# A hybrid decoder block on eight cores: the first stage's transposes move from TensorE to SyncE's DMA queue, and the gates' sums move between projections

## The chip, the cores and the metric

The kernel runs on all 8 cores of one Trainium2 chip, with no traffic between the cores. The time is the device time in microseconds of the slowest core for one execution. Before the change it is 2017.32 us, the median of 3 runs (2015.97 to 2018.75). Each core has TensorE (PE in the views), VectorE (DVE), ScalarE (ACT), GpSimd (POOL) and SyncE (SP), each with its own stream of instructions, and 16 DMA engines that serve the queues of all of them. An engine waits for another only by semaphores.

## The reference

For a residual stream x of 4 batches by 4096 tokens by 1024 channels, 16 learned meta tokens are put in front, and one layer is computed:

```
u      = rmsnorm(h, pre_norm_g)
proj   = u @ w_in            # cq 256, ckv 128, k_pe 32, z_mla 1024, fq fk fv 3 x 1024,
                             # f_logit 16, z_fox 1024, gate_a 1024, gate_b 1024
q      = rmsnorm(cq) @ w_uq  # 16 heads x (64 + 32 rotary)
kv     = rmsnorm(ckv) @ w_ukv
o_mla  = causal_attention(q, [k_nope, rope(k_pe)], v)
cum    = cumsum(log_sigmoid(f_logit + fox_forget_b))
o_fox  = causal_attention(fq, fk, fv, logit += cum[t] - cum[s])
y      = sig(gate_a) * W_a(o_mla * silu(z_mla)) + sig(gate_b) * W_b(o_fox * silu(z_fox))
out    = h + rmsnorm(y @ w_out, post_norm_g)     # meta tokens dropped
```

Matmuls run in bf16 with float32 sums; norms, rotary angles and gate sums are float32.

## The kernel before

Two cores share a batch. Every core holds all keys of its batch and owns every second block of 128 queries: its input `xl` has NB = 33 token blocks, block 0 with the meta tokens, and the even blocks from 2 on (`own`) are those whose queries it computes, 2048 in all.

**First stage** (`*_preamble`, one function an engine). It walks 33 token blocks in TURNS = 39 turns, each engine with its own lag. SyncE loads a block of [128 tokens x 1024] float32 into one of five buffers (L1305). ScalarE squares and sums it (L755), GpSimd turns the sum into 1/rms by a power (L1133, L1135), VectorE multiplies with it and the gain and writes bf16 into one of two tiles `xn` (L876). TensorE transposes the tile in eight matmuls with the identity into PSUM (L531), ScalarE copies that to uT (L723), the transposed activations on which every projection works. TensorE then makes the latents of the block from uT and the weights WL: cq, ckv, k_pe and the gate logit, 432 columns, or 176 without cq where the block has no queries here (L498). They lie in one of two banks of PSUM. ScalarE squares them (L773, L774), GpSimd makes the factors (L1141, L1143), VectorE scales them into LT and copies k_pe and gate logit to KF48 (L914, L915, L836), TensorE transposes LT (L509), and VectorE copies the result (L836). Every four blocks GpSimd turns k_pe (L1119 to L1125), TensorE transposes that (L523), and SyncE saves it to DRAM (L1318), from where it is spread over the keys' rows once blocks 0 to 23 and later all are saved (L1329). The tables of the queries' rotation are written to DRAM and read back once, in turn 13 (L1309, L1314). Some projections of the first head pair (`early`) are woven in.

**Attention.** `attention_plan` makes one list for all engines: 16 units (8 pairs of heads, MLA and FoX in turn), each with 72 groups of scores. For each group TensorE makes 1024 columns of scores (L628), ScalarE takes the exponential (L803), GpSimd masks diagonal blocks (L1216), and TensorE multiplies with the values three groups later (L645). Between the groups `place` puts projections of the next unit, as many columns as a budget allows, in PJ's two banks. In the first unit these items are the rest of the first pair's projections, then the gates' running sums (`cum` 0 to 16), then FoX keys, values, queries and gates. `cum` 0 is ScalarE's exp and ln of the gate logits (L796, L798), `cum` 1 VectorE's scan, `cum` 2 and 3 float32 matmuls with a triangle (L655, L656), after `cum` 3 VectorE splits the sums in three bf16 parts, and `cum` 4 to 16 are transposes (L661) whose rows VectorE copies to one of two tiles TKS and SyncE saves (L1348).

After attention come the branch matmuls and the output projection, which the change does not touch.

## Time and profile before

| | |
|---|---|
| median of 3 runs | 2017.32 us |
| the profiled execution | 2013.08 us |
| span of its slowest core | 2012.0 us |
| spans of the eight cores | 2004.9 to 2012.0 us |
| busy: PE / DVE / ACT / POOL | 1862.4 / 921.5 / 1339.6 / 464.9 us |
| chain that ended last | PE 78%, DVE 9%, issue 5%, ACT 4%, POOL 2%, DMA 2% |

The span runs from the first to the last instruction of the slowest core. Busy time is the sum of the instructions' durations. The chain is followed back from the last instruction, at each step to what released it. "Issue" is time in which nothing that the profile shows was waited for.

### The profile page before, as it was taken

To read this page: it belongs to the slowest core of one execution; us is meant where nothing else is said; L and a number is where in the kernel's file an instruction comes from. 1 tells how busy PE (TensorE), PEld (TensorE's weight loads), DVE (VectorE), ACT (ScalarE), POOL (GpSimd) and SP (SyncE) were. 2 spreads that over 40 slices of the span, in tenths; PEclk is the share of its full clock that TensorE was granted. 3 is DMA by queue.
4 is the path that set the end of the run, shared out by engine and by line. 5 is a ranking of instruction groups with operands and counts; after the bars stand their busy time and mean duration, and the time that the engine had idled before them with its cause. 6 is when DMAs were issued, how large, how long until landed. Compare 5 with 4: busy or idle time off the path is not lost.

```text
span 2012.0 us, 34435 instructions; the slowest of 8 cores (2004.9 to 2012.0 us)
## 1 busy us (share of the span) xinstructions
PE 1862.4 (93%) x11239; PEld 948.9 (47%) x11239; DVE 921.5 (46%) x1523; ACT 1339.6 (67%) x1569; POOL 464.9 (23%) x735
## 2 busy tenths in 40 slices
PE   3666999999999999999999999999999999899998
PEld 2443544454445444544554454445444544444443
DVE  5566435543643364446444633564355433222127
ACT  3784677777777777778777877777778776511123
POOL 4674112111211121111111111221121112112432
PEclk9897999999999999999999999999999999999999
DMA  5642001000110010000001000100010013065318
GB/s 157 166 113 38 25 4 30 17 7 6 27 18 6 6 27 18 6 14 19 17 9 25 9 15 9 25 14 12 6 29 9 7 44 83 3 139 104 54 23 292
DMA packets 47085, 82.07 MB, mean 41 GB/s; under 512 B 10816, under 2 KB 24640, under 8 KB 46720
## 3 DMA queue, kind: packets, MB, share of 16 engines
q1 hardware_dynamic: 32016, 56.43, 9.2%
q0 software_dynamic: 14896, 23.43, 7.8%
q8 instruction: 96, 1.57, 0.3%
q14 instruction: 77, 0.63, 0.1%
HBM read 85.17 MB, written 18.11 MB: 51 GB/s over the span
## 4 chain that ended last, share of the span: by engine, by line
PE 78%; DVE 9%; issue 5%; ACT 4%; POOL 2%; DMA 2%; SPq 0%; DVEq 0%; ACTq 0%; POOLq 0%
PE ST L628 20%; PE OP L645 20%; PE PJ L582 6%; PE PJ L577 5%; PE PJ L557 5%; DVE REGM L836 3%; PE PJ L586 3%; PE ST L692 2%; PE OP L690 2%; PE PJ L692 2%; PE ST L690 2%; ACT PTR L803 2%; PE PJ L498 1%; PE ST L707 1%; DVE SM L973 1%
## 5 line engine op out<-in xcount | busy, mean ns | idle before, releaser
L803 ACT ACTIVATE PTR<-ST 128x1024 bf16<-128x1024 f32 x1152 | 1150.4, 1024 | 391.2 <-PE ST L628 372.8
L836 DVE CAST REGF<-PJ 64x512 bf16<-64x512 f32 (+2 forms) x280 | 183.2, 654 | 454.3 <-PE PJ L582 183.8
L645 PE MATMUL OP<-PTR,REGF 128*128 128x512 bf16 (+3 forms) x1344 | 343.7, 348 | 11.4 <-POOL PTR L1216 8.9
L628 PE MATMUL ST<-REGM 128*128 128x512 bf16 (+3 forms) x1344 | 346.0, 351 | 8.5 <-ACT PTR L803 7.6
L628 PE MATMUL ST<-REGF 68*128 68x512 bf16 (+3 forms) x1344 | 344.2, 348 | 3.7 <-ACT PTR L803 0.7
L645 PE MATMUL OP<-PTR,REGM 128*128 128x512 bf16 (+3 forms) x1344 | 344.9, 350 | 2.3 <-DVE SM L981 2.3
L1216 POOL TENSOR_SCALAR_AFFINE_SELECT PTR<-PTR 128x128 bf16<-128x128 bf16 (+1 forms) x256 | 104.1, 407 | 739.8 <-ACT PTR L803 734.7
L645 PEld LDWEIGHTS OP<-PTR,REGF 128*128 128x128 bf16 x1344 | 124.1, 97 | 140.1 <-issue 18.9
L645 PEld LDWEIGHTS OP<-PTR,REGM 128*128 128x128 bf16 x1344 | 125.2, 98 | 130.3 <-issue 11.6
L628 PEld LDWEIGHTS ST<-REGF 68*128 68x128 bf16 x1344 | 118.2, 97 | 129.2 <-issue 35.9
L628 PEld LDWEIGHTS ST<-REGM 128*128 128x128 bf16 x1344 | 115.3, 98 | 126.7 <-issue 48.2
L836 DVE CAST REGM<-PJ 64x512 bf16<-64x512 f32 (+3 forms) x253 | 162.8, 653 | 22.5 <-PE PJ L571 14.0
L582 PEld LDWEIGHTS PJ<-WT,uT 128*128 128x128 bf16 x2112 | 131.1, 98 | 36.5
L582 PE MATMUL PJ<-WT,uT 128*128 128x128 bf16 x2112 | 145.1, 219 | 0.0
L1249 POOL TENSOR_TENSOR SM<-SM,REGM 64x512 bf16<-64x512 f32 x64 | 73.7, 1151 | 279.3 <-DVE SM L981 279.3
L577 PE MATMUL PJ<-uT,WT 128*128 128x512 bf16 (+1 forms) x576 | 136.7, 361 | 0.5 <-DVE REGF L836 0.5
L557 PE MATMUL PJ<-uT,WT 128*128 128x512 bf16 x488 | 128.7, 379 | 8.8 <-DVE REGM L836 8.8
L1249 POOL TENSOR_TENSOR SM<-SM,REGF 64x512 bf16<-64x512 f32 x64 | 73.6, 1151 | 251.9 <-DVE SM L981 222.5
L973 DVE STREAM_TRANSPOSE SM<-OP 64x512 f32<-64x512 f32 x128 | 91.2, 712 | 70.0 <-PE OP L645 67.9
L977 DVE STREAM_TRANSPOSE SM<-R 64x512 f32<-64x512 f32 x128 | 90.3, 706 | 13.5
L981 DVE TENSOR_TENSOR SM<-OP,SM 64x512 f32<-64x512 f32 x128 | 88.1, 688 | 17.8 <-DVE SM L977 11.1
L498 PE MATMUL PJ<-REGF,uT 128*128 128x176 bf16 (+1 forms) x264 | 50.5, 345 | 44.4 <-ACT uT L723 35.9
(168 smaller groups left out, 1628.9 us busy)
## 6 DMA issues: line engine op xcount, KB each, us to landing
REGF<-xl SPq DMA_DIRECT2D x33, 512.0 KB, 3.9
WT<-w_grp POOLq DMA_DIRECT2D x56, 256.0 KB, 6.5
og_rows<-SM SPq DMA_DIRECT2D x64, 128.0 KB, 1.7
REGM<-xl SPq DMA_DIRECT2D x16, 512.0 KB, 5.7
out<-REGF SPq DMA_DIRECT2D x22, 256.0 KB, 3.7
REGM<-og_rows SPq DMA_DIRECT2D x8, 512.0 KB, 9.3
REGF<-og_rows SPq DMA_DIRECT2D x8, 512.0 KB, 16.0
out<-SM SPq DMA_DIRECT2D x10, 256.0 KB, 3.1
```

What stands on the lines that cost most here:

```text
L557: t = te.matmul(out, lhsT=(WZM if p.mla else WF["z"])[:, c, :], rhs=urhs(c, p.i), start=(c == 0), stop=(c == 7))
L577: t = te.matmul(out[:, 0:tn], lhsT=WF["k"][:, c, :], rhs=uT[:, c, t0:t0 + tn], start=(c == 0), stop=(c == 7))
L582: t = te.matmul(out[:, j * 128:(j + 1) * 128], lhsT=uT[:, cc, blk * 128:(blk + 1) * 128], rhs=WF["v"][:, cc, :], start=(cc == 0), stop=(cc ...
L628: t = te.matmul(ST[s][:, bank, at:at + n], lhsT=key_block(G, blk)[0:rows, :], rhs=query_tile(G)[0:rows, G.M * 512 + off:(G.M + 1) * 512], ...
L645: t = te.matmul(OP[G.slot_o][:, off:512], lhsT=value_block(G, blk), rhs=PT[G.n % 4][:, c0:c0 + n], start=(G.first and j == 0), stop=(G.las ...
L803: ae.activation(out=PT[it.n % 4], in_=ST[it.n % 2][:, :, :].rearrange("p a b -> p (a b)"), func=AF.Exp, scale=float(MLA_SCALE if it.mla el ...
L836: ve.tensor_copy(out=out, in_=in_).then_inc(*dve_done.up(*event))
L973: ve.transpose(out=RT[drow, :], in_=OP[G.slot_o][drow, :]).then_inc(*dve_done.up(("rt0",) + key))
L977: ve.transpose(out=RT[drow, :].rearrange("p (b c) -> p b c", c=32), in_=R16[drow, :].unsqueeze(2).broadcast_to([64, 16, 32])).then_inc(*dv ...
L981: ve.tensor_tensor(out=TMP[orow, :], in0=OP[G.slot_o][orow, :], in1=RT[drow, :], op=ALU.mult).then_inc(*dve_done.up(("norm",) + key))
L1216: ge.affine_select(out=p, in_=p, pattern=[[0, len(at)], [1, 128]], compare_op=ALU.is_ge, fill=0.0, base=0, channel_multiplier=-1).then_inc ...
L1249: ge.tensor_tensor(out=OGS[slot][orow, :], in0=TMP[orow, :], in1=(SZM if it.mla else SZF)[orow, tok], op=ALU.mult).then_inc(*pool_done.up( ...
```

## The change

TensorE's transposes and ScalarE's copies of the token blocks go; SyncE issues one transposing DMA a block instead, from `xn` to uT, five turns behind the block's load. VectorE waits for that DMA before it writes an `xn` tile again. The latents of consecutive blocks lie in four banks instead of two. Lags grow by a turn, and the turns become items of the plan: turns 0 to 36 stand ahead of the first scores, turns 37, 38 and 39 each behind one of the first three score groups, with no filler placed until then. GpSimd loads WL once token block 0 has landed, in two parts, and fills the ones columns by a memset except for two blocks. The rest of the constants' loads are reordered. ScalarE's copies of early queries go to VectorE, and the early projections get other turns. In the first unit the steps `cum` 0 to 3 stand between the last projections of the first pair, the rest between FoX's keys and values, one each; TKS has four tiles.

```diff
-TURNS = NB + 6
-kps_turn = {b0 + n + 4: r for r, (b0, n) in enumerate(RUNS)}
+TURNS = NB + 7
+JOIN = NB + 3
+KPS_TURN = {b0 + n + 5: r for r, (b0, n) in enumerate(RUNS)}
...
-            early[8 * c + 14 + e] = proj(*it, early=True)
+            turn = (15 + e, 23 + e, 31 + (e // 2 if e < 4 else e - 2))[c]
+            early.setdefault(turn, []).append(proj(*it, early=True))
...
-                items += of_class(True, 0, 3, "kvqz") + [("latent_weights", 1)]
-                items += [("cum", k) for k in range(CUM_STEPS)]
-            for c in range(3):
-                items += of_class(False, pair, c, "kv")
+                k, kk, v, vv, q, z = of_class(True, 0, 3, "kvqz")
+                items += [("cum", 0), k, kk, ("cum", 1), v, vv, ("cum", 2), ("cum", 3), q, z, ("latent_weights", 1)]
+            first = [it for c in range(3) for it in of_class(False, pair, c, "kv")]
+            for e, it in enumerate(first):
+                items.append(it)
...
+    for i in range(JOIN + 1):
+        plan.append(("turn", i))
+    turn = JOIN + 1
...
+                if turn < TURNS:
+                    plan.append(("turn", turn))
+                    turn += 1
...
-    TKS = [view(REGF, 6400 + 1024 * i, [128, 512], BF16) for i in range(2)]
+    TKS = [view(REGF, at, [128, 512], BF16) for at in (6400, 7424, 14848, 15872)]
...
+    LB = [PJ[0][:, :], PJ[1][:, :], ST[0][:, 0, :], ST[1][:, 0, :]]
...
-        by_act = p.pair == 0 and p.mla and p.c < 3 and (p.kind == "k" or p.kind == "q" and u == p.uses[0][0])
+        by_act = p.pair == 0 and p.mla and p.c < 3 and p.kind == "k"
...
-            if 0 <= i - 2 < NB:
-                blk = i - 2
-                b = blk % 2
-                qt.wait_ge(wl_in, "all")
-                qt.wait_ge(act_done, ("ut", blk))
-                if blk >= 2:
-                    qt.wait_ge(dve_done, ("lat", blk - 2))
-                c0 = 0 if own(blk) else 256
-                for c in range(8):
-                    t = te.matmul(PJX[b][:, c0:432], lhsT=uT[:, c, blk * 128:(blk + 1) * 128], rhs=WL[:, c, c0:432], start=(c == 0), stop=(c == 7))
-                t.then_inc(*pe_done.up(("lat", blk)))
...
-            if 0 <= i - 1 < NB:
-                blk = i - 1
-                qt.wait_ge(dve_done, ("xn", blk))
-                if blk >= 2:
-                    qt.wait_ge(act_done, ("ut", blk - 2))
-                pjv = ST[blk % 2][:, 0, :].bitcast(BF16).rearrange("p (c t) -> p c t", c=8)
-                for c in range(8):
-                    t = te.transpose(out=pjv[:, c, :], in_=xn[blk % 2][:, c * 128:(c + 1) * 128], identity=ident_bf[:, :])
-                t.then_inc(*pe_done.up(("ut", blk)))
...
+        if 0 <= i - 2 < NB:
+            blk = i - 2
+            qt.wait_ge(wl_in[0], "all")
+            if own(blk):
+                qt.wait_ge(wl_in[1], "all")
+            qt.wait_ge(ut_in[blk % 2], blk)
+            if blk >= 4:
+                qt.wait_ge(dve_done, ("lat", blk - 4))
+            c0 = 0 if own(blk) else 256
+            for c in range(8):
+                t = te.matmul(LB[blk % 4][:, c0:432], lhsT=uT[:, c, blk * 128:(blk + 1) * 128], rhs=WL[:, c, c0:432], start=(c == 0), stop=(c == 7))
+            t.then_inc(*pe_done.up(("lat", blk)))
+            freed[(0, 1, "s0", "s1")[blk % 4]] = (dve_done, ("lat", blk))
...
-                qa.wait_ge(pe_done, ("ut", blk))
-                pjv = ST[blk % 2][:, 0, :].bitcast(BF16).rearrange("p (c t) -> p c t", c=8)
-                scalar_copy(uT[:, :, blk * 128:(blk + 1) * 128], pjv, ("ut", blk))
...
+                elif it.n == 3:
+                    qa.wait_ge(dve_done, ("lat", NB - 1))
+                    qa.wait_ge(pe_done, ("kps", 8))
+                else:
+                    qa.wait_ge(act_done, ("lsq", NB - 1))
...
+                qv.wait_ge(ut_in[blk % 2], blk - 2)
+            ve.scalar_tensor_tensor(out=xn[blk % 2], in0=xs[blk % 5], scalar=stat[:, blk * 8 + 2:blk * 8 + 3], in1=gpre_b,
+                                    op0=ALU.mult, op1=ALU.mult).then_inc(*dve_done.up(("xn", blk)))
...
+            if k >= 4:
+                qv.wait_ge(tk_saved[k % 4], k - 4)
+            vector_copy(TKS[k % 4][0:64, 0:nb * 128], PJX[b].bitcast(BF16)[0:64, 0:nb * 128], ("cum", u))
...
-        ge.dma_start(out=WL, in_=w_lat.rearrange("p (c n) -> p c n", c=8)).then_inc(*wl_in.up("all", 16))
...
+        for k, (c0, c1) in enumerate([(b0, min(b1, 2)), (max(b0, 2), b1)]):
+            if c0 >= c1:
+                continue
+            if k:
+                ge.memset(tile[:, c0:c1, 64:128], 2.0).then_inc(*pool_done.up(event))
+            else:
+                ge.tensor_scalar(out=tile[:, c0:c1, 64:128], in0=valid_t[:, c0:c1].unsqueeze(2).broadcast_to([128, c1 - c0, 64]), scalar1=2.0, scalar2=None,
+                                 op0=ALU.mult).then_inc(*pool_done.up((event, 0)))
...
+            w_lat_c = w_lat.rearrange("p (c n) -> p c n", c=8)
+            qg.wait_ge(x_in[0], 0)
+            for k, c in enumerate((slice(256, 432), slice(0, 256))):
+                ge.dma_start(out=WL[:, :, c], in_=w_lat_c[:, :, c]).then_inc(*wl_in[k].up("all", 16))
+            qg.wait_ge(consts_made, "all")
+        if i == 1:
+            qg.wait_ge(consts_in, "all")
+            pool_ones(VM, 0, NB, "vones_m")
...
+    def sync_turned(blk):
+
+        qs.wait_ge(dve_done, ("xn", blk))
+        se.dma_start_transpose(out=uT[:, :, blk * 128:(blk + 1) * 128], in_=xn[blk % 2]).then_inc(*ut_in[blk % 2].up(blk, 16))
...
+            if 0 <= i - 5 < NB:
+                sync_turned(i - 5)
+            if i == 14:
...
+                if i == b0 + n + 10:
...
```

SyncE's queue before, from the first constants to the fifteenth load (names: `xl` tokens, `SM` to `cs_rows` and back the rotary tables, `kpe_rows` the turned keys):

```order
L1305 DMA REGF<-xl 128x1024 x4
L1305 DMA REGF<-xl 128x1024 [waits dve_done,act_done] x9
L1309 DMA cs_rows<-SM 128x1x128 [waits act_done]
L1309 DMA cs_rows<-SM 128x1x128 x3
L1314 DMA REGM<-cs_rows 16x2048 [waits cs_rows_saved]
L1314 DMA REGM<-cs_rows 16x2048 x7
L1318 DMA kpe_rows<-SM 128x128 [waits dve_done]
L1305 DMA REGF<-xl 128x1024 [waits dve_done]
```

The same queue now, from the last pair before the rotary tables:

```order
L1328 DMA REGF<-xl 128x1024 [waits dve_done,act_done]
L1311 DMA_TRANSPOSE uT<-REGF 128x8x128
L1334 DMA cs_rows<-SM 128x1x128 [waits act_done]
L1334 DMA cs_rows<-SM 128x1x128 x3
L1339 DMA REGM<-cs_rows 16x2048 [waits cs_rows_saved]
L1339 DMA REGM<-cs_rows 16x2048 x7
L1343 DMA kpe_rows<-SM 128x128 [waits dve_done]
L1328 DMA REGF<-xl 128x1024 [waits dve_done,act_done]
L1311 DMA_TRANSPOSE uT<-REGF 128x8x128
```

Behind each load there now stands a transpose, so that what blocks the queue blocks uT. TensorE before, at the end of the first stage (L509, L523 transposes of latents and keys, L628 scores, L563 keys of the first pair):

```order
L509 MATMUL OP<-ident_bf,REGF 128x128
L557 MATMUL ST<-uT,WT 128x512 x8
L509 MATMUL OP<-ident_bf,REGF 128x128 x3
L523 MATMUL OP<-ident_bf,PTR 128x128
L523 MATMUL OP<-ident_bf,PTR 32x128
L628 MATMUL ST<-REGM 128x512 x2
L563 MATMUL PJ<-REGM,WT 128x512
L628 MATMUL ST<-REGM 128x512 x2
```

TensorE now at the same place (L514 and L542 are those transposes, L635 scores, L565 an early gate):

```order
L565 MATMUL ST<-uT,WT 128x512 x8
L514 MATMUL OP<-ident_bf,REGF 128x128 x4
L635 MATMUL ST<-REGM 128x512 x2
L514 MATMUL OP<-ident_bf,REGF 128x128 x3
L542 MATMUL OP<-ident_bf,PTR 128x128
L635 MATMUL ST<-REGM 128x512 x2
L542 MATMUL OP<-ident_bf,PTR 32x128
L635 MATMUL ST<-REGM 128x512 x2
L571 MATMUL PJ<-REGM,WT 128x512 x2
```

The last transposes of latents and keys moved behind the first scores. ScalarE before, from the first scores on (L803 exponentials, L745 a gate's tanh, L796 and L798 the forget gates):

```order
L803 ACTIVATE PTR<-ST 128x1024 [waits scores_done] x4
L803 ACTIVATE PTR<-ST 128x1024 [waits scores_done,values_done] x4
L745 ACTIVATE SM<-PJ 128x512 [waits proj_done,dve_done]
L796 ACTIVATE REGF<-FLh 128x528 [waits pool_done]
L798 ACTIVATE REGF<-REGF 128x528 [waits act_done]
```

ScalarE now (L810 exponentials, L798 and L800 the forget gates):

```order
L810 ACTIVATE PTR<-ST 128x1024 [waits scores_done,act_done]
L810 ACTIVATE PTR<-ST 128x1024 [waits scores_done] x2
L798 ACTIVATE REGF<-FLh 128x528 [waits pool_done]
L800 ACTIVATE REGF<-REGF 128x528 [waits act_done]
L810 ACTIVATE PTR<-ST 128x1024 [waits scores_done,dve_done,pe_done]
```

The forget gates moved from behind the eighth exponential to behind the third.

## Rows read from the trace of the kernel before

**Rows 1.** The page's table of engines: busy us, share, instructions.

```profile
PE 1862.4 (93%) x11239; PEld 948.9 (47%) x11239; DVE 921.5 (46%) x1523; ACT 1339.6 (67%) x1569; POOL 464.9 (23%) x735
```

**Rows 2.** Windows: length, then busy us by engine, clock, DMA share, GB/s.

```profile
46.64:155.43 108.79, 69.84 (x572) 46.26 (x573) 68.66 (x162) 82.04 (x188) 76.01 (x139) 0.89 0.50 135
155.43:165.32 9.89, 7.00 (x30) 2.98 (x30) 4.20 (x15) 2.52 (x7) 4.53 (x11) 0.80 0.01 3
165.00:232.00 67.00, 53.60 (x298) 25.98 (x299) 36.09 (x63) 37.57 (x39) 22.79 (x28) 0.85 0.26 46
```

**Rows 3.** Chain of waits to 240 us: start, length, what it ran on.

```profile
24.75 3.86 DMA WT<-w_uq
...
35.99 5.59 POOL REGM L1107
...
46.64 3.04 PE PJ L498 x8
...
155.43 3.04 PE PJ L498 x8
```

**Rows 4.** Waits from 20 to 155 us: total, times, longest.

```profile
PE PJ L498 <- ACT uT L723: 35.9, 26, 3.4
DVE REGF L876 <- POOL stat L1135: 25.9, 19, 4.0
```

**Rows 5.** Groups by line from 50 to 154 us: busy us, mean ns, idle before.

```profile
L876 DVE SCALAR_TENSOR_TENSOR REGF<-REGF,stat 128x1024 bf16<-128x1024 f32 x27 | 34.6, 1281 | 18.3 <-POOL stat L1135 17.8 <-PE ST L531 0.4
L1143 POOL TENSOR_TENSOR stat<-stat,mhalf 128x2 f32<-128x2 f32 (+1 forms) x27 | 28.9, 1071 | 4.0
L723 ACT ACTIVATE uT<-ST 128x1024 bf16<-128x1024 bf16 x27 | 27.6, 1023 | 7.1 <-PE ST L531 6.3
```

**Rows 6.** DMA issues: size, median us to landing; and SyncE's issue in ns.

```profile
REGF<-xl SPq DMA_DIRECT2D x33, 512.0 KB, 3.9
...
REGM<-cs_rows SPq DMA_DIRECT2D x8, 128.0 KB, 5.1
REGM<-kpe_rows SPq DMA_DIRECT2D x4, 192.0 KB, 4.2
...
kpe_rows<-SM SPq DMA_DIRECT2D x7, 32.0 KB, 1.7
...
L1305 SPq DMA_DIRECT2D REGF<-xl x33: 327/328/759, 2.9 to 133.4; - x33
```

**Rows 7.** Windows in which the rotary tables are read back.

```profile
70.00:72.00 2.00, 1.35 (x4) 0.59 (x5) 1.35 (x2) 1.43 (x3) 1.85 (x3) 0.64 1.02 135
72.00:74.00 2.00, 2.00 (x10) 1.13 (x9) 0.53 (x3) 0.16 (x1) 1.62 (x6) 0.50 0.96 123
```

**Rows 8.** Timeline of SyncE's queue: start, length, what it issued.

```profile
60.86 2.57 SPq L1309 DMA_DIRECT2D cs_rows<-SM  x4
64.99 3.56 SPq L1314 DMA_DIRECT2D REGM<-cs_rows  x8
...
141.46 2.04 SPq L1329 DMA_DIRECT2D REGM<-kpe_rows  x4
```

**Rows 9.** Timeline of the start: start, length, what, idle before and its releaser.

```profile
14.58 1.28 ACT L755 ACT_TABLE_LOAD   x1 [14.58 <-DMA REGF<-xl]
...
24.13 1.33 PE L498 MATMUL PJ<-REGF,uT 128*128 128x176 bf16 x8 [3.38 <-ACT uT L723]
```

**Rows 10.** Timeline around the gates' sums, on GpSimd and VectorE.

```profile
168.39 0.13 POOL L1162 MEMSET REGF<- 128x16 f32 x1
...
191.46 0.43 DVE L1036 TENSOR_SCALAR REGF<-REGF 128x528 f32<-128x528 f32 x1
...
198.26 0.50 DVE L1053 TENSOR_SCALAR REGF<-REGF 128x256 bf16<-128x256 f32 x1
```

**Rows 11.** Waits from 165 to 232 us.

```profile
PE PJ L661 <- DVE REGF L1053: 6.1, 1, 6.1
PE ST L628 <- ACT PTR L803: 4.1, 2, 2.9
```

342 lines of the change are left out of this document (166 added, 176 removed).

## The prediction

> **What bounds the kernel now.** I read the page's table of engines first [rows 1]: TensorE is busy for 1862.4 us, 93% of the span of 2012.0, so nearly all time after the first stage is TensorE's own work, and this change takes none of that away. What it can win lies where TensorE idles, so I cut the span into stretches [rows 2]: from 46.64 to 155.43 us (first stage) TensorE is busy 69.84 of 108.79 us; from 155.43 to the first attention scores at 165.32 it works through the tail; from 165 to 232 it is busy 53.60 of 67. Then the chain of waits [rows 3] gives the pace: the latent matmuls of token block 4 start at 46.64 and those of block 32 at 155.43, 28 blocks in 108.79 us, 3.885 us each. The table of waits [rows 4] says what makes the pace: TensorE's latent matmuls waited 35.9 us for ScalarE's copy of the transposed block and VectorE's normalisation 25.9 us for GpSimd's statistics. No engine is full; the groups by line [rows 5] and the stretch [rows 2] make 2.9 us of ScalarE, 2.7 of GpSimd and 2.5 of VectorE a block (82.04, 76.01 and 68.66 over 28). It is a ring of latencies: transpose, copy, latents, squares, and ScalarE runs three of its links in order.
>
> **The loop of a block after the change.** Gone are 8 transposing matmuls and the 1.02 us copy of uT on ScalarE (27 of 1023 ns in the stretch of [rows 5]). ScalarE falls to 2.9 - 1.0 = 1.9 us a block, so it is no longer near the bound; GpSimd stays at 2.7 and VectorE, with six query copies that come over from ScalarE, near 2.5. What comes in is a transposing DMA behind every token load on SyncE's queue. The order rows of SyncE show it: load of block b+5, then the transpose of block b. Only two xn tiles exist, and xn(b+2) waits for transpose b to land. So two blocks cost one turn of this ring: the normalisation 1.28 us [rows 5]; the token load issued before the transpose, 0.33 us of SyncE and 3.9 us to its landing [rows 6]; the transpose's own issue (taken as 0.33 us like the load's, unknown) and its own transfer, which no row shows. From below it is 256 KB at the rate of the token loads: those move 512 KB a block, and the 16 DMA engines are busy half of the time [rows 2], 0.50 x 3.885 = 1.9 us a block, so 0.95 us for half the bytes. From above, among rows of this trace, it is the rate of small rows: while the rotary table's copies were read back, full DMA engines moved 123 to 135 GB/s [rows 7], 2.0 us for 256 KB. The ring is then 1.28 + 0.33 + 3.9 + 0.33 + 0.95 = 6.8 us from below and 7.8 from above, 3.4 to 3.9 us a block; DMA work alone would be 1.9 + 0.95 = 2.85 to 3.9. A transfer of another kind could lie outside both ends, and a transpose is another kind; I take 3.5 us a block, nearest to the lower end, because its source rows are 2 KB and not the 256 to 512 bytes of [rows 7]. A gain of 28 x 0.385 = 10.8 us.
>
> The Trainium skill speaks of this twice, in two directions. "Advanced Engine Details and Errata", section "X-Bar Transpose (TRN2)", says that such transposes run as fast as plain DMAs, at 350 to 400 GB/s; by it the transfer is an estimated 0.7 us and the block 3.3. No run here shows it yet.
>
> **Start and end of the first stage.** Before, the first latents started at 24.13 us [rows 9] and block 4's at 46.64: the chain holds 5.59 us of GpSimd filling the ones columns and 3.86 us of waiting for w_uq there [rows 3]. The fill becomes a small tensor_scalar and a memset and moves ahead of the data, so it holds nobody up even at its old length, and 22.5 us for four blocks becomes 4 x 3.5 + 3.9 = 17.9. The first latents I leave at 24 us: the weights now start behind token block 0, which helps block 0 (ScalarE waited for it until 14.58 us [rows 9]), but the first transpose is queued behind six token loads and the gain row. Gain 4.6 us. Against it, SyncE now carries the transposes past two long pieces of work. At turn 14 it writes and reads the rotary tables, from 60.86 to 68.55 us [rows 8], 7.7 us in which no transpose goes out; one transpose is in flight, 3.5 us of cover, so it costs 4.2. At turn 34 it waits 1.7 us for saved rows [rows 6] and issues four reads in 2.04 us [rows 8], and their 768 KB (4.2 us to landing) lie in the queue ahead of the last three transposes: about 4.5 us. Before, both were off the path, since the token loads ran five blocks ahead.
>
> **The join.** From the latents of block 32 to the first scores were 9.89 us [rows 2]. The last three turns now stand one behind each of the first three score groups (order rows of TensorE), and four latent banks take VectorE's emptying off TensorE. I halve it: gain 5 us; nothing if the first scores wait for the rotary rows, which now land late (bound from below 0, from above 7).
>
> **The gates' sums.** Between 165 and 232 us TensorE idles 13.4 us [rows 2]; the named waits are 6.1 us for VectorE's split of the sums and 4.1 us for exponentials that stood behind the gate's two table loads, the rest is small [rows 11]. VectorE's chain runs from 191.46 to 198.76 us [rows 10], 7.3 us, and TensorE's next instruction but two needed it. Now query and gate projections lie between, whose banks are free until VectorE's query copies: some 5 of 7.3 us are covered, and four row buffers end VectorE's waits for saved rows, which reached TensorE as part of the rest. Gain 7 us. The price: the gate's exp and ln now stand in ScalarE's order behind the third exponential, and wait for GpSimd's SEG, which before was ready at 168.5, 13 us after block 32's latents [rows 10]. Scores that begin 5 us after those latents would run into it: 3.5 us (0 if GpSimd is quick, 6 if not). Net gain 3.5. Later bias rows and FoX copies have slack of tens of microseconds.
>
> **Sum.** -10.8 - 4.6 + 4.2 + 4.5 - 5 - 3.5 = -15.2 us. The profiled execution took 2013.1 us, 1.1 more than its span, and comes out at 1997.9; the median of the runs shown is 2017.3, 4.2 above the profiled one, so the forecast is 2002.1, said as 2002. Every 0.1 us of a block is 3.2 us of the total (32 blocks), so the change breaks even at 3.5 + 15.2/32 = 4.0 us a block.
>
> **Rivals.**
> A, the forecast: the two-tile ring sets a pace near 3.5 us, 2002 us, its own range 1991 to 2012. Chance 0.42.
> B, the transposes are nearly free and GpSimd becomes the bound at its 2.7 us plus gaps, about 3.0 us a block. For it: GpSimd's power for the latents took 1.07 us on average [rows 5], once a block, beside a second power, the sums with epsilon and the keys' rotation, so its 2.7 us don't shrink. Against it: the ring above already holds 3.9 us of a load's landing. Gain 16 us more, 1986. Chance 0.21.
> C, the transpose moves like small rows, 2.0 us of all DMA engines, and DMA becomes the bound at 3.9 to 4.0 us: 2015 to 2018, within 0.2% of before (4 us, about what a measurement of this kernel can tell). Chance 0.10.
> D, slower: the transposing DMA is no bandwidth matter but a serial one, block upon block of 128 x 128, and holds the queue or SyncE. The deciding point is a pace over 4.0 us. Nothing in the trace excludes it, because no DMA of it moves 2-byte elements; for it speaks that a plain 128 KB read of 16 partitions took 5.1 us to land against 3.9 for a 512 KB token load [rows 6], so shape already outweighs bytes here. If 256 KB cost twice such a read's landing less its fixed part (1.7 us, a small save [rows 6]), 6.8 us, then a block costs 1.9 + 6.8 = 8.7 us and the kernel 2002 + 32 x 5.2 = 2168 us; a mild form, 4.4 us a block, gives 2031. Chance 0.27, a third of it mild.
> The Trainium skill's page "VectorE: DVE Perf Modes", section "The three transpose paths", gives 1309 ns for a 128 x 128 bf16 transpose by DMA against 390 ns on TensorE; were the eight of a block done one after another, an estimate by that page is 10.5 us a block, which lies with D. The trace before shows nothing of the kind on the DMA's side.
> That the gates' new order gains nothing is inside A's range (3.5 us).
>
> **How the numbers follow.** The range leaves out the severe half of D (0.17) and a sliver of B: 1982 to 2045. Faster by over 0.2%: A and B and a little of C, 0.65; within 0.2%: most of C, 0.08; slower: D, 0.27.
>
> **What would show it.** Step by step in the changed profile: the starts of the latent matmuls, 3.5 us apart (3.0 in B, 4 in C, over 4.4 in D), with the wait ahead of them named as the DMA of uT, and VectorE's normalisation waiting for the same; the transposes' time from issue to landing, near 5 to 6 us behind a load, and SyncE's issue near 0.33 us; two holes in the row of latents, around turns 14 and 34; first scores near 160 us; TensorE's idle time in the 67 us after them down from 13.4 to under 10, with ScalarE waiting for GpSimd once, early. I am wrong if SyncE's issue itself takes microseconds, or if the first stage ends after 165 us.

## The result: slower by 0.83%, and the profile after

The changed kernel takes 2033.51 us (median of five runs, 2029.9 to 2245.89) against 2017.32 (2014.0 to 2018.75); the ratio is 1.0083, 95% interval 1.007 to 1.0097. The forecast was 2002 and faster. The time lies inside the range, the sign is wrong. Some executions of any kernel here run slower, with the cores of one die at a lower granted clock (2245.89 is one); the ratios and intervals leave them out.

The page of the changed kernel: the engines' busy time, the DMA packets, and the hardware queue with packets, MB and share of 16 engines' span.

```profile
PE 1839.0 (91%) x10771; PEld 935.5 (46%) x10975; DVE 920.3 (45%) x1529; ACT 1306.2 (64%) x1530; POOL 459.3 (23%) x738
...
DMA packets 83867, 90.69 MB, mean 45 GB/s; under 512 B 46704, under 2 KB 61552, under 8 KB 83504
...
q1 hardware_dynamic: 66864, 65.09, 12.1%
```

The same two lines of the page before:

```profile
DMA packets 47085, 82.07 MB, mean 41 GB/s; under 512 B 10816, under 2 KB 24640, under 8 KB 46720
...
q1 hardware_dynamic: 32016, 56.43, 9.2%
```

ScalarE lost 33 us of work, as 33 copies of 1.02 us make. TensorE's 23 us less [rows 1] don't measure its work: the page has 10975 weight loads and only 10771 matmuls, so some 200 matmul records are missing. What came in on the hardware queue is 8.66 MB in 34,848 packets: 1,056 a block, by size in the trace 1,024 of 256 bytes, which make the 256 KB, and 32 of 4 bytes. The queue's time went from 0.092 x 2012.0 = 185 us to 0.121 x 2028.9 = 245, so each of the 33 transposes added about 1.8 us of all 16 engines (143 GB/s). Summed by size over the trace, some 1.4 us of it are the 256-byte packets themselves (22 ns each from 24 to 175 us); the rest is the token loads' 4,096-byte packets, which took 257 ns each where they had taken 211.

Windows of the changed kernel (length, then busy us by engine, granted clock, DMA share, GB/s), and below them three of the kernel before:

```profile
24.00:64.00 40.00, 19.10 (x97) 11.51 (x98) 22.61 (x47) 16.45 (x46) 23.29 (x41) 0.79 1.06 211
64.00:78.00 14.00, 0.34 (x5) 0.17 (x3) 2.45 (x7) 1.52 (x4) 5.44 (x12) 0.54 0.88 158
84.00:104.00 20.00, 13.08 (x70) 7.57 (x72) 12.48 (x32) 12.13 (x33) 13.85 (x27) 0.74 0.97 206
104.00:165.00 61.00, 33.58 (x191) 19.49 (x192) 38.98 (x89) 27.30 (x78) 36.69 (x71) 0.75 0.73 164
```

```profile
24.00:64.00 40.00, 22.40 (x148) 14.70 (x149) 27.12 (x45) 22.88 (x50) 29.43 (x44) 0.95 0.48 140
64.00:78.00 14.00, 9.09 (x70) 5.90 (x67) 6.87 (x18) 9.08 (x22) 8.80 (x18) 0.77 0.91 198
84.00:104.00 20.00, 12.41 (x94) 8.36 (x94) 12.59 (x32) 14.63 (x35) 12.71 (x25) 0.83 0.44 134
```

The DMA engines, half idle before, are now at 0.88 to 1.06 up to 104 us and at 0.73 behind it (the share adds up the packets' times; above 1 they overlap). From 64 to 78 us TensorE does 0.34 us of work where it did 9.09 (0.3 to 1.6 on the eight cores, 7.3 to 9.6 before). The waits say the same, on TensorE, VectorE and GpSimd (24 to 175 us: total, times, longest), where [rows 4] named ScalarE's copy and GpSimd's statistics:

```profile
PE PJ L526 <- DMA uT<-REGF: 51.0, 14, 27.6
POOL stat L1160 <- ACT PTR L780: 48.2, 12, 11.7
PE ST L526 <- DMA uT<-REGF: 39.8, 9, 13.7
DVE REGF L879 <- DMA uT<-REGF: 33.7, 12, 10.8
POOL WT L1207 <- DMA WT<-w_uq: 4.8, 1, 4.8
```

Now the transposing DMA by itself, all 33 of them (duration on SyncE in ns, min/median/max, and from issue to landing), against the 328 ns of a load [rows 6]:

```profile
L1311 SPq DMA_TRANSPOSE uT<-REGF x33: 1232/1237/6030, 12.3 to 161.6; - x33
...
DMA to landing us min/median/max: 2.7/5.3/15.2
```

**Where it ran as forecast.** The chain of waits of the changed kernel (start, length, what) shows the two-tile ring:

```profile
42.83 1.30 DVE REGF L879
44.24 0.33 SPq L1328
44.62 4.93 DMA uT<-REGF
49.64 1.29 DVE REGF L879
...
56.51 1.30 DVE REGF L879
```

Normalisation, load's issue, transpose, next normalisation of that tile: 6.81 and 6.87 us for two blocks, the lower end of the 6.8 to 7.8 forecast. The load's landing is inside: the load issued at 44.24 landed at 48.60, and the transpose 0.94 us behind it, at 49.54. That is 3.4 us a block, where the kernel before took 4.0 for the same blocks (5 to 11) and 3.885 on average.

**Where it did not.** SyncE's queue in the timeline, at the start and at the rotary tables (start, length, what it issued):

```profile
12.30 6.03 SPq L1311 DMA_TRANSPOSE uT<-REGF  x1
...
59.64 2.61 SPq L1334 DMA_DIRECT2D cs_rows<-SM  x4
65.38 3.59 SPq L1339 DMA_DIRECT2D REGM<-cs_rows  x8
...
72.42 4.47 SPq L1311 DMA_TRANSPOSE uT<-REGF  x1
```

An issue of the transpose takes 1.24 us for most blocks; the four longest, 3.4 to 6.0 us, stand behind bursts of other transfers. I read that as the queue's backlog reaching the issuing engine. The second hole, at turn 34, is in the chain: block 29's latents start at 151.23 us and block 30's at 160.33.

At 92 us, and mostly from 110 us on, the chain leaves the two-tile ring (start, length, what; block 22's latents to block 26's):

```profile
124.89 3.04 PE ST L526 x8
...
128.46 0.60 ACT REGM L731
...
130.96 0.73 POOL stat L1162
...
133.76 1.20 DVE REGF L879
...
135.47 5.31 DMA uT<-REGF
...
140.91 2.91 PE ST L526 x8
```

It runs through latents, an early projection and ScalarE's copy of it, the squares, GpSimd's factors, VectorE's scaling and copies ahead of the next normalisation, and the transposing DMA: 16.0 us for four blocks, 4.0 each, where the kernel before took 15.3 for the same four. Here the DMA's 5.3 us stand in a second, longer ring, and the change gains nothing.

A table from the timelines of the slowest cores: the start of the normalisation of every block (33 of them), as time taken by groups of blocks. The forecast's column is its 3.5 us a block with its two holes; "small copy" is an experiment below.

| blocks | before | forecast | changed | small copy |
|---|---|---|---|---|
| 4 to 5 | 3.1 | 3.5 | 8.3 | 9.4 |
| 5 to 11 | 24.1 | 21.0 | 21.1 | 20.3 |
| 11 to 12 (rotary tables) | 4.5 | 7.7 | 14.0 | 12.9 |
| 12 to 20 | 31.4 | 28.0 | 29.8 | 27.5 |
| 20 to 30 | 36.8 | 35.0 | 42.9 | 39.9 |
| 30 to 32 | 8.4 | 11.5 | 9.6 | 8.2 |
| sum | 108.2 | 106.7 | 125.7 | 118.2 |

The kernel before started block 4 at 42.82 us and the changed one at 34.57. The lead was 6.1 us at block 11 (70.05 against 63.94); it turned into 3.4 us behind at block 12 and 9.3 behind at block 32 (151.04 against 160.29). The 8.3 us of block 5 are GpSimd's statistics behind its wait for w_uq (4.8 us in the waits above), which moved from turn 1 to turn 4 and was not removed; before, that hole lay between blocks 3 and 4.

By the starts of the latent matmuls, in which the forecast was made, the changed kernel took 122.6 us from block 4 to block 32 where the forecast's terms make 106.7. Too many are 2.9 us at block 5, 6.8 at block 10 (the tables), 2.1 from 10 to 20, 4.6 from 20 to 29 and 1.1 at block 30 (turn 34); 1.7 are too few elsewhere.

**The marks.** Medians over the eight cores of the profiled executions: first latents, end of block 32's latents, first scores, first scores of the second unit (the first FoX unit), and the difference of the last two, which is unit 0's length. All experiments stand in it. How finely it can be read is seen from four nearly equal kernels (changed, plain copy, three tiles, block-major): unit 0's lengths lie within 1.6 us, the first scores within 3.8. The experiments were timed beside the kernel before, and the changed kernel was not timed again; three of these four, at 2031.3 to 2031.4 us, are the nearer measure for whole times, and a difference of 2 us on the whole says nothing.

| kernel | first latents | end | scores | unit 1 | unit 0's length |
|---|---|---|---|---|---|
| before | 22.9 | 158.0 | 165.4 | 290.6 | 125.2 |
| changed | 26.2 | 167.3 | 172.4 | 305.4 | 133.0 |
| e1 sums alone | 22.6 | 157.9 | 165.4 | 294.4 | 129.0 |
| e2 sums back | 27.7 | 169.1 | 173.9 | 303.9 | 130.0 |
| e3 plain copy | 27.5 | 166.6 | 171.8 | 304.6 | 132.8 |
| e4 three tiles | 26.7 | 167.8 | 172.6 | 306.2 | 133.6 |
| e5 reads spread | 27.6 | 164.4 | 169.0 | 301.7 | 132.7 |
| e6 start-up alone | 28.8 | 159.9 | 167.1 | 293.4 | 126.3 |
| e7 start-up, join | 27.1 | 156.7 | 163.4 | 290.6 | 127.2 |
| e8 block-major | 28.0 | 171.4 | 175.6 | 307.6 | 132.0 |
| e9 wide copy | 26.5 | 163.4 | 167.8 | 300.0 | 132.2 |
| e10 small copy | 26.4 | 156.9 | 161.6 | 293.0 | 131.4 |
| e11 weights early | 23.8 | 154.4 | 161.4 | 287.9 | 126.5 |
| e12 early, join | 24.0 | 155.3 | 161.9 | 288.5 | 126.6 |
| e13 whole weights | 19.8 | 149.9 | 156.1 | 282.0 | 125.9 |
| e14 whole, spread | 19.8 | 151.4 | 157.8 | 284.4 | 126.6 |
| e15 three back | 28.2 | 168.0 | 172.9 | 302.6 | 129.7 |

So the changed kernel loses 9.3 us by the end of the latents, gets 2.3 back to the first scores (7.4 us between them before, 5.1 now), and loses 7.8 in unit 0: 14.8 at unit 1, where the whole is 16.2 by the medians.

### The profile page after: what moved, and what is told of

Its sections match the earlier page's. It is cut to its first block, busy times and chain, and to the rows that moved or that the text cites. A ratio compares the mean times of both kernels' runs of the same rounds, so it can differ in the third digit from the quotient of the medians.

```text
span 2028.9 us, 33652 instructions; the slowest of 8 cores (2022.5 to 2028.9 us)
## 1 busy us (share of the span) xinstructions
PE 1839.0 (91%) x10771; PEld 935.5 (46%) x10975; DVE 920.3 (45%) x1529; ACT 1306.2 (64%) x1530; POOL 459.3 (23%) x738
## 2 busy tenths in 40 slices
DMA packets 83867, 90.69 MB, mean 45 GB/s; under 512 B 46704, under 2 KB 61552, under 8 KB 83504
## 4 chain that ended last, share of the span: by engine, by line
PE 74%; DVE 9%; DMA 6%; issue 5%; ACT 3%; POOL 1%; SPq 1%; DVEq 0%; ACTq 0%; POOLq 0%
PE ST L635 20%; PE OP L652 19%; PE PJ L589 6%; PE PJ L565 5%; PE PJ L584 5%; DMA uT<-REGF 4%; DVE REGM L842 3%; PE PJ L593 3%; PE PJ L701 2%; PE ST L701 2%; PE OP L699 2%; PE ST L699 2%; ACT PTR L810 2%; DVE SM L978 1%; DVE SM L982 1%
## 5 line engine op out<-in xcount | busy, mean ns | idle before, releaser
L810 ACT ACTIVATE PTR<-ST 128x1024 bf16<-128x1024 f32 x1152 | 1150.0, 1023 | 396.5 <-PE ST L635 378.3
L635 PE MATMUL ST<-REGF 68*128 68x512 bf16 (+3 forms) x1344 | 344.2, 348 | 4.5 <-ACT PTR L810 1.0
L652 PE MATMUL OP<-PTR,REGM 128*128 128x512 bf16 (+3 forms) x1317 | 339.1, 349 | 7.4 <-POOL PTR L1232 4.1
L652 PE MATMUL OP<-PTR,REGF 128*128 128x512 bf16 (+3 forms) x1279 | 329.5, 347 | 14.7 <-POOL PTR L1232 8.3
L635 PE MATMUL ST<-REGM 128*128 128x512 bf16 (+3 forms) x1270 | 329.9, 349 | 13.4 <-ACT PTR L810 5.4
L635 PEld LDWEIGHTS ST<-REGF 68*128 68x128 bf16 x1344 | 117.9, 97 | 129.7 <-issue 37.2
L635 PEld LDWEIGHTS ST<-REGM 128*128 128x128 bf16 x1344 | 115.7, 98 | 124.0 <-issue 46.5
L565 PE MATMUL PJ<-uT,WT 128*128 128x512 bf16 x488 | 129.6, 380 | 14.7 <-DVE REGM L842 14.7
L986 DVE TENSOR_TENSOR SM<-OP,SM 64x512 f32<-64x512 f32 x128 | 88.1, 689 | 17.8 <-DVE SM L982 11.1
L565 PEld LDWEIGHTS PJ<-uT,WT 128*128 128x128 bf16 x488 | 46.8, 97 | 73.0 <-issue 18.8
```

Source lines behind the costliest of these rows:

```text
L565: t = te.matmul(out, lhsT=(WZM if p.mla else WF["z"])[:, c, :], rhs=urhs(c, p.i), start=(c == 0), stop=(c == 7))
L635: t = te.matmul(ST[s][:, bank, at:at + n], lhsT=key_block(G, blk)[0:rows, :], rhs=query_tile(G)[0:rows, G.M * 512 + off:(G.M + 1) * 512], ...
L652: t = te.matmul(OP[G.slot_o][:, off:512], lhsT=value_block(G, blk), rhs=PT[G.n % 4][:, c0:c0 + n], start=(G.first and j == 0), stop=(G.las ...
L810: ae.activation(out=PT[it.n % 4], in_=ST[it.n % 2][:, :, :].rearrange("p a b -> p (a b)"), func=AF.Exp, scale=float(MLA_SCALE if it.mla el ...
L986: ve.tensor_tensor(out=TMP[orow, :], in0=OP[G.slot_o][orow, :], in1=RT[drow, :], op=ALU.mult).then_inc(*dve_done.up(("norm",) + key))
```

## Experiments

**The gates' sums alone.** In the kernel before, the sums' steps move between the projections, with four tiles:

```diff
-                items += of_class(True, 0, 3, "kvqz") + [("latent_weights", 1)]
-                items += [("cum", k) for k in range(CUM_STEPS)]
...
+                k, kk, v, vv, q, z = of_class(True, 0, 3, "kvqz")
+                items += [("cum", 0), k, kk, ("cum", 1), v, vv, ("cum", 2), ("cum", 3), q, z, ("latent_weights", 1)]
...
+                if at == 0 and e < CUM_STEPS - 4:
+                    items.append(("cum", 4 + e))
...
-    TKS = [view(REGF, 6400 + 1024 * i, [128, 512], BF16) for i in range(2)]
+    TKS = [view(REGF, at, [128, 512], BF16) for at in (6400, 7424, 14848, 15872)]
```

> The kernel before with one part of the change alone: the gates' sums between the projections and four row tiles; the first stage is as before. Theory S (the new order itself costs time in the first attention unit, as the changed kernel's first unit is 6.3 us longer from first scores to first FoX scores): 4 to 7 us slower than before, about 2022 us. Rival F (the forecast's: the order gains 3.5 us, and the longer first unit comes from the last turns that are placed among the scores): 2 to 5 us faster than before.

Measured: 2021.42 us, ratio 1.0023 (1.0013 to 1.0034), 4.6 us slower by the ratio: theory S held. The first scores come at the same 165.4 us, unit 1's 3.8 us later. Windows of this kernel, and of the one before:

```profile
165.00:185.00 20.00, 13.76 (x58) 5.93 (x56) 14.26 (x24) 10.30 (x14) 15.48 (x21) 0.74 0.39 70
185.00:205.00 20.00, 12.71 (x58) 5.90 (x56) 13.67 (x22) 9.82 (x10) 2.95 (x4) 0.83 0.00 1
205.00:225.00 20.00, 16.25 (x86) 7.66 (x85) 9.02 (x18) 9.88 (x11) 6.02 (x10) 0.83 0.21 30
```

```profile
165.00:185.00 20.00, 15.77 (x70) 7.01 (x70) 9.81 (x16) 14.63 (x16) 13.26 (x16) 0.78 0.56 80
185.00:205.00 20.00, 13.26 (x55) 5.86 (x54) 14.28 (x24) 5.45 (x7) 3.60 (x5) 0.70 0.12 20
205.00:225.00 20.00, 17.57 (x108) 8.35 (x107) 9.36 (x20) 13.05 (x13) 5.07 (x6) 1.00 0.18 48
```

TensorE works 42.7 of 60 us where it worked 46.6: 3.9 us lost, half of it before 185 us. The chain of this kernel goes there through GpSimd's fills and ScalarE's exp and ln (lines 1157, 1163, 799) instead of through scores. The changed kernel shows the two places in its own chain and waits (172 to 232 us):

```profile
194.43 3.70 DVE REGF L842 x3
...
199.30 0.70 DVE REGM L842
200.14 0.59 PE PJ L565
```

```profile
PE PJ L565 <- DVE REGM L842: 5.7, 1, 5.7
...
ACT REGF L798 <- POOL REGF L1178: 2.2, 1, 2.2
```

VectorE's 3.7 us of sums' work are still in one piece, and now the copy that frees TensorE's next projection stands behind them. The wait for VectorE's split, 6.1 us [rows 11], became this one of 5.7.

**The sums put back.** The changed kernel with the old place of the steps (the same lines, reversed; four tiles stay).

> The changed kernel with the gates' sums back in their old order (behind the first pair's projections, in one run), four row tiles kept. Theory S: 4 to 7 us faster than the changed kernel, first FoX scores about 127 us after the first scores as before. Rival F: no faster than the changed kernel, or slower by 3.

Measured: 2030.57 us, ratio 1.0068 (1.0051 to 1.0085). Unit 0 is 3.0 us shorter; the first stage is no better. On the whole it stands where the three variants that changed nothing stand, not 4 to 7 us below, so the marks alone speak here, and 3.0 is twice their fineness. Both kernels together put the sums' price at 3.0 to 3.8 us in unit 0.

**A plain DMA in place of the transposing one.** The kernel leaves out the transposing, so its projections read other data:

```diff
-        se.dma_start_transpose(out=uT[:, :, blk * 128:(blk + 1) * 128], in_=xn[blk % 2]).then_inc(*ut_in[blk % 2].up(blk, 16))
+        se.dma_start(out=uT[:, :, blk * 128:(blk + 1) * 128], in_=xn[blk % 2].rearrange("p (c t) -> p c t", c=8)).then_inc(*ut_in[blk % 2].up(blk, 16))
```

> The changed kernel with the transposing DMA of each block replaced by a plain DMA of the same 256 KB from xn to uT (same waits, same queue, uT then holds untransposed data, so the numbers computed are others). Theory D (the first stage is bound by the DMA engines' work, of which a transpose takes 1.7 us a block against 0.9 for a plain copy): the steady pace falls from 3.6 to about 3.0 us and the first scores come 20 to 30 us earlier, the kernel ends near 2008. Rival R (the ring of two xn tiles sets the pace, through the fixed latency of a transfer): pace falls by half a transfer's difference at most, 0.4 us a block, first scores 10 us earlier, about 2020.

Measured: 2031.32 us, ratio 1.0069 (1.0054 to 1.0084). Both expectations fell. Its issue is half as long, and nothing else changes:

```profile
L1311 SPq DMA_DIRECT2D uT<-REGF x33: 593/606/2370, 13.3 to 164.2; - x33
```

It landed in 5.1 us at the median, made 83,339 packets, and the first scores came at 171.8 us. A copy in rows of 256 bytes costs what the transpose costs, so it is neither the transposing nor SyncE's longer issue.

**Three tiles instead of two.**

```diff
-    xn = [view(REGF, 20480 + 2048 * i, [128, 1024], BF16) for i in range(2)]
+    xn = [view(REGF, 20480 + 2048 * i, [128, 1024], BF16) for i in range(2)] + [XN2[:, :]]
...
-            if blk >= 2:
-                qv.wait_ge(ut_in[blk % 2], blk - 2)
...
+            if blk >= 3:
+                qv.wait_ge(ut_in[blk % 3], blk - 3)
...
```

> The changed kernel with three xn tiles instead of two (a third in free memory), so the normalisation waits for the transpose three blocks back. Theory D (DMA engines' work is the bound): the pace stays near 3.6 us, at most 3 us gained over all. Rival R (the ring of two tiles): the ring's 7 us are shared by three blocks, the pace falls to GpSimd's and DMA's floor near 3.0, and the first scores come 15 to 20 us earlier.

Measured: 2031.44 us, ratio 1.0074 (1.0059 to 1.0089); first scores at 172.6, as theory D said. The ring that paces the loop can be loosened, and nothing is won: the DMA share is 0.98 from 24 to 64 us and 0.94 from 84 to 104 in this kernel, so the engines' work stands right behind the ring.

**Another layout for what the transpose writes.** uT becomes [128, 33, 8, 128], so that each block is one 2 KB piece on every partition.

```diff
-    uT = sb("uT", [128, 8, T], BF16)
+    uT = sb("uT", [128, NB, 8, 128], BF16)
...
-        se.dma_start_transpose(out=uT[:, :, blk * 128:(blk + 1) * 128], in_=xn[blk % 2]).then_inc(*ut_in[blk % 2].up(blk, 16))
+        se.dma_start_transpose(out=uT[:, blk, :, :], in_=xn[blk % 2]).then_inc(*ut_in[blk % 2].up(blk, 16))
```

> The changed kernel with uT laid out block by block, so that each block's transposing DMA writes 2 KB in one piece on every partition where it wrote eight pieces of 256 bytes. Theory (the small pieces are made by the layout of the tile written): half the packets or fewer, the DMA share of 24:64 falls below 0.8, latents at 3.0 to 3.3 us a block, the first scores 8 to 20 us earlier than the changed kernel's, about 2015 to 2025 us. Rival (the transposing DMA itself moves small pieces whatever the layout): packets and share as before, 2030 to 2034 us.

Measured: 2031.43 us, ratio 1.007 (1.0053 to 1.0087). The packets are the changed kernel's to the last one (83,867), the share is 0.95, the median landing 5.3 us. The first scores are 3.2 us later, for which I have no cause. The transposing DMA moves 256-byte pieces in either layout; the theory fell and its rival held.

**A plain DMA with 2 KB rows.** The same layout, and the transpose replaced, so the projections read untransposed data:

```diff
-        se.dma_start_transpose(out=uT[:, blk, :, :], in_=xn[blk % 2]).then_inc(*ut_in[blk % 2].up(blk, 16))
+        se.dma_start(out=uT[:, blk, :, :].rearrange("p c t -> p (c t)"), in_=xn[blk % 2]).then_inc(*ut_in[blk % 2].up(blk, 16))
```

> The same layout with a plain DMA of 2 KB rows in place of the transposing one, so the projections read untransposed data. Theory (the first stage is bound by the DMA engines' work on small rows): 1024 rows of 256 bytes become 128 of 2 KB; the share of 24:64 falls to 0.6 or 0.7, the landing to under 2.5 us, the pace to what the engines set (3.0 to 3.3 us a block), the first scores at 155 to 163 us (172 in the changed kernel), the whole at 2010 to 2022 us. Rival (bound by the chain of statistics, xn and its buffer, whatever the DMA): first scores within 3 us of the changed kernel's, 2028 to 2034 us.

Measured: 2024.27 us, ratio 1.0039 (1.0024 to 1.0054). Its page and one window:

```profile
DMA packets 53771, 90.69 MB, mean 45 GB/s; under 512 B 12384, under 2 KB 27232, under 8 KB 53408
```

```profile
24.00:64.00 40.00, 18.61 (x90) 10.98 (x90) 21.90 (x43) 15.58 (x45) 23.11 (x40) 0.83 0.85 219
```

The same bytes in 30,100 fewer packets are worth 4.6 us at the first scores (7.8 against the transposing DMA in the same layout) and some 7 on the whole against the three variants, about half of the loss. By size in the trace, the 2,048-byte packets of a block took 0.7 us of all 16 engines where the 256-byte ones took some 1.4. The theory's effect was there and its numbers missed: the share fell to 0.85 and not to 0.6 or 0.7, the copy landed in 4.8 us at the median and not under 2.5, blocks 5 to 11 took 3.4 us each, and 167.8 us is later than the 155 to 163 expected.

**A copy of 32 KB.** A plain DMA of one channel group of eight, which all projections read:

```diff
-        se.dma_start_transpose(out=uT[:, :, blk * 128:(blk + 1) * 128], in_=xn[blk % 2]).then_inc(*ut_in[blk % 2].up(blk, 16))
+        se.dma_start(out=uT[:, 0, blk * 128:(blk + 1) * 128], in_=xn[blk % 2][:, 0:128]).then_inc(*ut_in[blk % 2].up(blk, 16))
...
```

> The changed kernel with an eighth of the transfer: a plain DMA of the first of eight channel groups, 32 KB in rows of 256 bytes, which all projections read. It says what is left of the first stage when this transfer is nearly free. Theory (the DMA engines are the bound): share of 24:64 at about that of before (0.5), pace 2.9 to 3.2 us a block, first scores at 150 to 160 us, the whole 2005 to 2020 us. Rival (GpSimd or the chain of one block binds as soon as the transfer shrinks): first scores not before 165 us, 2022 to 2030 us.

Measured: 2018.69 us, ratio 1.0012 (1.0001 to 1.0023). Two windows of it:

```profile
24.00:64.00 40.00, 20.54 (x99) 12.29 (x99) 23.25 (x47) 17.22 (x49) 25.66 (x44) 1.00 0.68 166
64.00:78.00 14.00, 1.83 (x6) 0.81 (x7) 3.60 (x11) 0.75 (x2) 4.91 (x11) 0.54 0.77 157
```

With the transfer nearly free the latents end 10.4 us earlier than in the changed kernel and the first scores come 3.8 us before the kernel before's; unit 0, 6.2 us too long, takes it back. So 12.4 of the 14.8 us at unit 1 hang on the transfer, more than the 9.3 lost by the end of the latents, and even a free one doesn't make this version win. The pace was to fall to 2.9 to 3.2 us a block, and blocks 5 to 11 took 3.4, hardly less than the changed kernel's 3.5: VectorE's normalisation now waits for GpSimd's statistics instead (16.0 us from 24 to 175 us, 9 times), so another bound stands close behind this one, and the first scores at 161.6 us miss the 150 to 160 of the theory. The last column of the table of blocks says what it does not hang on: the hole at the rotary tables is still 12.9 us, and TensorE still works only 1.83 of 14 us there.

**The tables' reads spread.** In the changed kernel:

```diff
+            if 15 <= i <= 18:
                 qs.wait_ge(cs_saved, 3)
-                for k in range(8):
+                for k in range(2 * (i - 15), 2 * (i - 15) + 2):
```

> The changed kernel with the eight reads of the rotary table issued two a turn in turns 15 to 18, where it waits for the table's two writes and then issues all eight in one go at turn 14. Theory (the hole at 64 to 78 us is SyncE's queue: a write issue of 2.61 us, a wait of 3.1 and 3.59 us of reads stand in front of two transposes): the hole shrinks by 3 to 6 us, the first scores at 167 to 170 us (172.4), the whole 2 to 5 us below the changed kernel's. Rival (DMA work bounds: the same 1 MB is moved whenever it is asked for): the hole is smeared over the turns 15 to 18, first scores within 1.5 us of 172.4, the whole at 2030 to 2034 us.

Measured: 2025.96 us, ratio 1.0049 (1.0034 to 1.0064); first scores at 169.0.

```profile
64.00:78.00 14.00, 5.06 (x30) 2.81 (x30) 6.47 (x16) 5.23 (x18) 9.14 (x19) 0.74 1.02 202
```

TensorE's work from 64 to 78 us goes from 0.34 to 5.06 us, 3.4 us are won at the first scores and 5 to 7 on the whole, more than the 2 to 5 expected; the interval is clear of the changed kernel's and not of block-major's. Block 12 starts 4.4 us after block 11 (14.0 in the changed kernel), and the next eight take 34.3 us (29.8 there): of the hole's 10 us some 5 come back and the rest is spread over the turns behind it, as the rival said. The same bytes, asked for later and in pairs, cost less, so half of this hole was the order of SyncE's queue; the other half is, as I read it, the engines' work for 1 MB more.

**The start-up edits alone.** In the kernel before, with its transposes on TensorE:

```diff
-        ge.dma_start(out=WL, in_=w_lat.rearrange("p (c n) -> p c n", c=8)).then_inc(*wl_in.up("all", 16))
...
+        qg.wait_ge(x_in[0], 0)
+        for k, c in enumerate((slice(256, 432), slice(0, 256))):
+            ge.dma_start(out=WL[:, :, c], in_=w_lat_c[:, :, c]).then_inc(*wl_in[k].up("all", 16))
...
+            if i == 1:
+                qg.wait_ge(consts_in, "all")
+                pool_ones(VM, 0, NB, "vones_m")
...
-            if i == 1:
+            if i == 4:
                 pool_latent_weights(0)
...
```

> The kernel before with the start-up edits alone: positions, valid and block 0's x lead SyncE's queue, the latent weights come in two parts behind block 0, ones is set to one by GpSimd, the latent projections start at turn 4, ScalarE's warm-up and the angles' spread as in the changed kernel. The transposes stay on TensorE and ScalarE, the plan and its join are those of before. Theory (these edits cost nothing where the DMA engines are not full; in the changed kernel they were buried under its full engines): the first latents start by 23 us or earlier, the first stage ends 1 to 3 us before that of before, the whole is 2 to 4 us faster (2012 to 2014). Rival (the order of these loads and the later latents are themselves a loss): first latents at 25 to 27 us, the whole 2 to 4 us slower (2018 to 2020).

Measured: 2017.12 us, ratio 0.9996 (0.9982 to 1.0009), no change. The first latents moved from 22.9 to 28.8 us, and its chain says what they waited for:

```profile
1.98 5.34 DMA REGF<-xl
...
7.93 21.50 DMA REGF<-w_lat
```

Block 0 has landed at 7.3 us (14.5 before), and the weights take 21.5. By block 4's latents the lag is made up (medians: 44.7 us, before 45.4), since the fill of ones no longer stands there; the wait for w_uq moved behind it (7.1 us from block 4 to 5, before 5.4), and at the end of the latents the kernel is 1.9 us late. Neither expectation held: the first latents are later than both said, and the whole is unchanged.

**The weights at the head of the queue.** The wait for block 0 goes:

```diff
-        qg.wait_ge(x_in[0], 0)
```

> The kernel with the start-up edits alone, and the latent weights at the head of GpSimd's queue as in the kernel before (still in two parts), not behind block 0. Theory (with the weights behind block 0's rows, five x loads of 512 KB share the engines with them and they land 21.5 us after their issue, so the first latents start at 28.8 us where they started at 22.9): first latents at 19 to 23 us, the first scores at 161 to 165 us (165.4 before, 167.1 with the weights behind), the whole 2012 to 2015 us and the first version ahead of before. Rival (the first stage is bound by the engines' work over its 33 blocks, so a later start was caught up and an earlier one is lost again): first scores at 165 to 166 us, the whole at 2015.5 to 2018 us.

Measured: 2014.86 us, ratio 0.9981 (0.997 to 0.9991), the first version ahead of before, with first scores and whole where the theory put them. But the latents start at 23.8 us only, and the two parts are no faster from issue to landing (size, us to landing):

```profile
REGF<-w_lat POOLq DMA_DIRECT2D x1, 512.0 KB, 28.5
REGF<-w_lat POOLq DMA_DIRECT2D x1, 352.0 KB, 24.7
```

**The join alone.** The plan's new join on the kernel with the start-up edits (turns become items, the last two stand behind the first scores):

```diff
+JOIN = NB + 3
...
+    for i in range(JOIN + 1):
+        plan.append(("turn", i))
...
                 plan.append(("score", G))
+                if turn < TURNS:
+                    plan.append(("turn", turn))
...
```

> The kernel before with the start-up edits and the new join: the last two turns of the first stage stand behind the first scores of unit 0; the transposes stay on TensorE and ScalarE, the sums where they were. Against the kernel with the start-up edits alone (2017.1 us; end of latents 159.9, first scores 167.1, unit 1's first scores 293.4). Theory (the join buys 2 to 3 us of nearness and pays as much or more inside unit 0): first scores 164 to 165.5 us, unit 0 up to unit 1's scores 129 to 131 us long (126.3), the whole at 2016 to 2021 us. Rival (the join is a gain that the full DMA engines hid in the changed kernel): unit 0 at 126 to 128 us, the whole at 2012 to 2015 us.

Measured: 2014.9 us, ratio 0.9986 (0.9976 to 0.9997), against 0.9996 (0.9982 to 1.0009) without the join: inside the rival's range, as unit 0's 127.2 us are. The intervals overlap. The end of the latents and the first scores are 6.7 us apart, where they were 7.2, and unit 0 is 0.9 us longer. What is gained lies before the join, at the end of the latents (156.7 against 159.9), where this edit has no part that I could name.

**Early weights and the join.** The last kernel with the weights at the head of the queue, by the one line above.

> The kernel before with what has paid: the start-up edits with the latent weights at the head of GpSimd's queue, and the join (first scores ahead of the last two turns). Transposes on TensorE and ScalarE, sums where they were. Theory (the two gains are in different places, 0.9981 for the early weights and 2.8 us at unit 1's first scores for the join, so they add up): first scores 157 to 159.5 us, unit 1's first scores at 284 to 286.5 us, the whole at 2010.5 to 2013.5 us, ratio 0.9965 to 0.998. Rival (both only move the first stage's end toward the same limit, what unit 0 waits for): first scores 157 to 160 us but unit 1's no earlier than 287.5 us, the whole at 2014 to 2016 us.

Measured: 2013.21 us, ratio 0.9977 (0.9966 to 0.9987); without the join it was 0.9981. Unit 1's first scores come at 288.5 us, as the rival said, and no earlier than with the early weights alone (287.9), so the marks show one gain and not two; the whole lies in the theory's range and not in the rival's, and first scores at 161.9 us are later than both said. By both pairs the join is worth 0 to 2 us, and half a microsecond where it stands.

**The weights whole.** From that kernel, one DMA again:

```diff
-            for k, c in enumerate((slice(256, 432), slice(0, 256))):
-                ge.dma_start(out=WL[:, :, c], in_=w_lat_c[:, :, c]).then_inc(*wl_in[k].up("all", 16))
+            ge.dma_start(out=WL, in_=w_lat.rearrange("p (c n) -> p c n", c=8)).then_inc(*wl_in.up("all", 16))
...
```

> The kernel with early weights and the join, and the latent weights loaded whole again (one DMA with rows of 864 bytes, 11.1 us to landing in the kernel before, where the first part of the two with rows of 352 bytes took 24.7). Theory (row size, not place, made the weights late): first latents at 17 to 20 us (24.0), first scores 157 to 160 us (161.9), unit 1's first scores at 285 to 287 us, the whole 2009 to 2012.5 us if before stands at 2016. Rival (the start is caught up by the loop in any case, as with the start-up edits): first latents earlier but first scores at 161 to 162.5 us and the whole at 2012.5 to 2015 us.

Measured: 2009.43 us, ratio 0.9962 (0.9949 to 0.9975): 7 us faster than the kernel before, the best version of this case. The same 864 KB land sooner, though the first blocks of x land beside them:

```profile
REGF<-w_lat POOLq DMA_DIRECT2D x1, 864.0 KB, 15.0
```

The packets differ by more than the rows of 352, 512 and 864 bytes say. GpSimd's queue up to 30 us (packets, MB, share), here and in the kernel with two parts:

```profile
q0 software_dynamic: 144, 0.88, 19.0%
```

```profile
q0 software_dynamic: 2080, 0.88, 27.4%
```

Whole, the load is 128 packets of 6,912 bytes and 16 small ones; in two parts it is 2,048 of 352 and 512 bytes. The first latents start at 19.8 us (24.0), the first scores come at 156.1 (161.9), earlier than the theory said. On the whole it is 3 us by the ratios, whose intervals overlap. So the split cost 4 us at the start and more behind it; whether by the packets' size or by two transfers being asked for, no run separates.

**The spread without transposing DMAs.** The reads in pairs as above, in turns 14 to 17, in the last kernel.

> The same kernel as the one with whole weights, and the rotary table's eight reads two a turn in turns 14 to 17. Theory (without transposing DMAs nothing urgent stands behind the reads on SyncE's queue, since loads run five blocks ahead): within 1.5 us of the kernel without the spread. Rival (the reads' full DMA engines, share 0.91 from 64 to 78 us, cost the loop time as such): 2 to 4 us faster than it.

Measured: 2010.06 us, ratio 0.9964 (0.9951 to 0.9978), no difference, as the theory said. The reads in one go are harmless where only loads with five blocks in hand stand behind them.

**Three parts taken back from the changed kernel.** The sums' old place, the weights whole and at the head, the reads spread.

> The changed kernel with three of its parts taken back or mended: the sums' old order, the latent weights whole and at the head of GpSimd's queue, the rotary table's reads spread over four turns. The transposing DMA, the join and the four banks stay. Theory (the loss of 16 us is a sum: about 3 for the sums, 4.4 for the reads, 1 to 3 for the weights' load, the rest the transposes' own work of the DMA engines): 2021 to 2025 us, first scores at 165 to 168 us, unit 0 about 130 us long up to unit 1's scores. Rival (one bound, the full DMA engines, stands behind all of them, and mending one part after another gains less each time): 2025 to 2028 us.

Measured: 2033.21 us, ratio 1.0068 (1.0042 to 1.0093), which is 2016.42 x 1.0068 = 2030 us. The sum theory fell, and the rival's 2025 to 2028 is missed as well, on the slow side. The reads spread alone had given 1.0049, the sums back alone 1.0068; the interval is wide enough to hold either. Unit 0 is 129.7 us, as the sums' old place makes it, but the first scores come at 172.9 and not at 169.0 as with the reads spread alone. The first latents start at 28.2 us, since they wait for transposes and not for weights, the token loads of the first 60 us land after 7.3 us (4.8 in the changed kernel), and from 78 to 104 us the DMA share is 1.03. I read it so: where the engines are full, what is mended at one place is asked for again at the next. No run shows it by itself.

## Why the prediction was wrong

15.2 us were to be won, and at unit 1 14.8 are lost. Of these 30 us, 16.0 arise by the end of the latents (6.7 won were forecast, 9.3 lost), 2.7 at the join and 11.3 in unit 0 (3.5 won were forecast for the sums, 7.8 are lost). The steps that failed are the transpose's work for the DMA engines, the cover at the rotary tables, the start, and the sums' gain.

**The pace of the free ring: right.** 3.4 us a block was read, 3.5 taken, and the ring's parts were the right ones: 3.9 us for the load's landing and 0.95 behind it were taken, 4.36 and 0.94 measured. But it is the chain only up to about 110 us, and not all the way.

**The transpose's work for the DMA engines: mis-sized.** I took 0.95 us a block "from below", because the source rows are 2 KB; it is 1.8 us, 1.4 of its own packets and the rest in slower token loads. It was the destination's piece that counted: 256 bytes, as two layouts and a plain copy with the same pieces show; with 2 KB pieces on both sides it was 0.7. With 1.9 us for the loads this made 3.7 us of a 3.9 us block. Made nearly free, the transfer gives back 10.4 us at the end of the latents, a little in nearly every stretch of the table. That the upper bound of 2.0 us lay near the measured 1.8 was luck. I took [rows 7] for rows of 256 to 512 bytes, but the first of its two windows holds only packets of 8 KB and some of 4 bytes:

```profile
DMA packets 66, 0.27 MB, mean 135 GB/s; under 512 B 33, under 2 KB 33, under 8 KB 33
```

They are the tables' reads, at 960 ns a packet, and say nothing of small rows. The Trainium skill ("Advanced Engine Details and Errata", section "X-Bar Transpose (TRN2)") says such a transpose runs as fast as a plain DMA, and gives 350 to 400 GB/s. The first half agrees with the runs in a narrow sense, since a plain DMA with 256-byte rows took the same time; the rate does not: 256 KB in 1.4 us of the engines are some 185 GB/s here, and 143 by the queue's growth.

**SyncE's issue: wrong by four times.** 0.33 us was taken from a load; it is 1.24, and 4 to 6 with a full queue. By the plain copy (0.61 us, no gain) this did not decide.

**The holes: the cover was wrong.** I charged 4.2 us to the rotary tables, 7.7 us of the queue less 3.5 that one transfer in flight was to cover. Block 12 started 14.0 us after block 11, 10.5 more than the forecast's pace. The tables and the saved keys held the queue from 59.64 to 69.43 us, the next transpose was issued at 70.44, and its landing took 7.4 us in full engines instead of 4.9; with two tiles nothing runs ahead meanwhile. Small copies leave 12.9 us of it, the spread reads take 3.4 us of it back at the first scores. The hole at turn 34 was charged with 4.5 us and cost 5.6 (9.1 us from block 29's latents to block 30's, less 3.5). What I did not charge at all is blocks 20 to 30: 7.9 us over the forecast by the normalisations, of which the transfer's size explains 3.0 (small copy). There the chain runs through the second ring, latents, squares, factors, scaling and normalisation, at 4.0 us a block; the prediction had only the two-tile ring. What each part of it costs no run shows.

**The start: mis-sized.** -4.6 us was forecast for the removed fill and w_uq. Block 4's latents came 3.4 us earlier (43.28 against 46.64), since the fill went. The wait for w_uq moved three turns and still costs 4.8 us of GpSimd's time, so block 5's came 6.4 us later and not 3.5: little is left of the gain. I counted the weights behind block 0 as help; in two parts they took 18 to 22 us to land. Alone, these edits gain nothing (0.9996); with the weights at the head, whole, and the join they are the best version.

**The join: mis-sized.** 5 us were forecast; the changed kernel shows 2.3 at the first scores, the pairs without transposing DMAs 0.5 there and 0 to 2 on the whole.

**The gates' sums: wrong sign.** -3.5 us forecast, gain 7 less price 3.5. Runs: 3.0 to 3.8 us lost in unit 0, 4.6 on the whole. The price's place was right: the first 20 us of unit 0 lose 2.0 us with ScalarE behind GpSimd's fill, less than the 3.5 forecast. The gain was not there, and 1.9 us more are lost instead. By the chain, new work between the steps on TensorE doesn't shorten VectorE's 3.7 us, in whose order the copy that TensorE wants next stands behind them; no run moves that copy.

**Unit 0's 7.8 us.** By the marks: sums 3.0 to 3.8, start-up edits 1.1 to 1.3 (e6, e11), join 0.1 to 0.9 (e12, e7), the transfer's size 1.6 (changed less small copy). That is 5.8 to 7.6; what is left is within the reading's fineness, and so are all of these terms but the sums'.

**The rivals.** C named the right resource, the DMA engines, at nearly the right price, but let it end at 2015 to 2018, without the holes. D's mild form gave 2031 us at 4.4 us a block, and 125.7 / 28 = 4.5 was measured; yet its mechanism, a serial transpose, fell with the plain copy. The numbers agree for another reason: a free ring at 3.4 us, and stretches that cost 19 us net over the forecast. The severe D fell too: the transposes that had no load ahead of them landed 2.7 us after their issue. B fell with the small copy, where the pace stayed at 3.4 us. Both signs of being wrong that the prediction named came: SyncE's issue takes microseconds, and the first stage ends at 167.3 us.

## What to carry to other kernels

Before work moves from a compute engine to DMA, count its packets by the smaller of source and destination piece (here the destination's 256 bytes, with 2 KB at the source) and add their engine time to what the queue moves in the same stretch; "half idle" DMA engines had no room for 256 KB in 256-byte pieces. A transfer inside a loop's ring makes every issue ahead of it on its queue part of the ring, so a burst that was harmless behind prefetched loads cost 10 us there. Follow every other ring that the new transfer enters, too: behind 110 us the slower one was through the statistics. Take a bundle apart before judging it: two of its parts, with one load left whole, made a kernel 0.38% faster than before.

## What the runs showed of the hardware

- A transposing DMA of 128 x 1024 bf16 splits into 1,024 packets of 256 bytes and 32 of 4, whichever of two layouts it writes; they took 1.4 us of all 16 engines, 1.24 us of issue and at least 2.7 us to land. A plain DMA of the same bytes with 2 KB pieces took 0.7 us of the engines.
- Behind a load on the same queue the transpose landed 0.94 us after it (48.60 and 49.54 us), 4.9 us after its own issue.
- The same issue on SyncE took 1.24 us for most blocks and 6.03 and 4.47 us behind bursts; a plain DMA's went from 0.59 to 2.37.
- Weights of 864 KB landed in 11.1 us (before) and 15.0 (e13) as one DMA of 6,912-byte packets; in two DMAs of 352- and 512-byte packets the later part took 22.0 to 28.5 us, in the same company of token loads.
- TensorE's granted clock in the 14 us of the hole was 0.50 to 0.59 on the eight cores, with 0.3 to 1.6 us of work; before, 0.70 to 0.92 with 7.3 to 9.6 us (0.5 and 1.0 are its two levels, 1.2 and 2.4 GHz). From 24 to 64 us it was 0.79 to 0.98 before and 0.72 to 1.00 after, so the change shows no effect on it there.
